# Weights of the first three units laid out by chunks of x, and squares placed behind the next casts

### What does this kernel compute?

```python
def rms_norm(x, g):
    y = x * lax.rsqrt(jnp.mean(x * x, axis=-1, keepdims=True) + EPS)
    return y * g

h = rms_norm(x, norm_g)
proj = jnp.einsum('bsd,de->bse', h, w_in)
q, k, v, g_attn, xr, g_lru, m_attn, m_lru = jnp.split(proj, split_points, axis=-1)
q, k = rms_norm(q, q_norm_g), rms_norm(k, k_norm_g)            # per head of 128
ya = moba_attention(q, k, v) * silu(g_attn)                    # block-sparse, causal
yb = rg_lru(causal_depthwise_conv(xr, ...), ...) * silu(g_lru) # a scan over the tokens
merged = sigmoid(m_attn) * (ya @ w_up_attn) + sigmoid(m_lru) * (yb @ w_up_lru)
x = x + merged @ w_out
x = x + (p @ w_ple) * sigmoid(rms_norm(x, ple_norm_g) @ w_ple_gate + b_ple_gate)
```

### Which lines change?

The slabs of units 0 to 2 hold their 48 blocks in the order of the chunks of x (chunk 0 for units 0, 1, 2, then chunk 1, and so on). TensorE takes them in that order, two to a piece, and waits for each chunk of x by itself. The loads are put in another order. In the scheduler's model the square of slab i waits for the cast of the next slab of x and for that of a weight slab. All three units count as ended with the last of the six slabs.

```diff
 def make_loads(slabs):
-    loads = [("x", 0), slabs[0], ("x", 1), slabs[1], ("x", 2), slabs[2], ("x", 3), slabs[3], ("x", 4), ("x", 5), ("x", 6), slabs[4], ("x", 7), slabs[5]]
+    loads = [("x", 0), slabs[0], ("x", 1), slabs[1], ("x", 2), slabs[2], ("x", 3), ("x", 4), slabs[3], ("x", 5), slabs[4],
+             ("x", 6), slabs[5], ("x", 7)]
     return loads + slabs[6:]
-FIRST_PIECES = [(0, 0), (0, 1), (1, 0), (1, 1), (0, 2), (2, 0), (0, 3), (1, 2), (2, 1), (1, 3), (2, 2), (2, 3), (0, 4), (0, 5), (1, 4), (0, 6), (1, 5), (2, 4), (0, 7), (1, 6), (2, 5), (1, 7), (2, 6), (2, 7)]
+FIRST_BLOCKS = [(k, u) for k in range(KC) for u in range(FIRST)]
+def first_blocks(slab, j):
+    _, n, s = slab
+    at = (s * FIRST + n) * HALF + j * PAIR
+    return [(j * PAIR + i,) + FIRST_BLOCKS[at + i] for i in range(PAIR)]
...
-            step("act", "x_sq", i, 1.07, [("act", "x_hi", i)] + ([("dve", "x_add", max(i - 4, 1))] if i >= 4 else []), 5.0)
+            step("act", "x_sq", i, 1.07, [("act", "x_hi", i), ("act", "hi", splits[1 + i // 2]), ("act", "x_hi", min(i + 1, XT_SLABS - 1))] + ([("dve", "x_add", max(i - 4, 1))] if i >= 4 else []), 5.0)
...
-        step("act", "lam", 0, 0.3, [("act", "x_hi", 0)], 8.0)
+        step("act", "lam", 0, 0.3, [("act", "hi", splits[2])], 8.0)
...
-            step("dve", "xr_take", n, 0.7, [("pe", "slab", ("unit", u, 1)), ("dve", "root", 0),
+            step("dve", "xr_take", n, 0.7, [("pe", "slab", ("unit", max(u, FIRST - 1), 1)), ("dve", "root", 0),
...
-        own = [(("unit", u, i // 4), i % 4) for u, i in FIRST_PIECES]
-        own += [(s, j) for s in splits[2 * FIRST:] for j in range(PIECES[s[0]])]
+        own = [(s, j) for s in splits for j in range(PIECES[s[0]])]
...
-                    needs.append(("dve", "x_lo", s * XT_SLABS // 2 + j))
+                    needs.append(("dve", "x_lo", max(k for _, k, _ in first_blocks(slab, j)) // PAIR))
...
+UNIT_END.update({u: UNIT_END[FIRST - 1] for u in range(FIRST)})
...
-                        if w == 0 and j < PAIR:
+                        if w == 0 and j == 0:
                             pe.wait_ge(w_first_split, 1)
-                        elif w == 0 or j == 0:
+                        elif j == (PAIR if w == 0 else 0):
                             wait_split(pe, w)
...
-                        if w == 0 and j == 0:
-                            pe.wait_ge(x_first, 1)
-                            unit_chunks(main[0][:, :], split, 0, [0])
-                            pe.wait_ge(x_split, 1)
-                            unit_chunks(main[0][:, :], split, 0, [1])
-                            continue
-                        if n < FIRST:
-                            pe.wait_ge(x_split, s * XT_SLABS // 2 + j + 1)
...
-                        mm = unit_chunks(main[n % 3][:, :], split, s, range(PAIR * j, PAIR * (j + 1)))
+                        if n < FIRST:
+                            for c, k, u in first_blocks(SLABS[w], j):
+                                pe.wait_ge(x_split if k % PAIR else x_first, k // PAIR + 1)
+                                mm = unit_chunk(main[u][:, :], split, c, k)
+                        else:
+                            for c in range(PAIR * j, PAIR * (j + 1)):
+                                mm = unit_chunk(main[n % 3][:, :], split, c, s * HALF + c)
...
+        if what == "unit" and n < FIRST:
+            for j in range(PIECES["unit"]):
+                for c, k, u in first_blocks(SLABS[w], j):
+                    kind, h = UNITS[u]
+                    w_slabs[row, :, c * P:(c + 1) * P] = w_in[k * P:(k + 1) * P, OFF[kind] + h * P:OFF[kind] + (h + 1) * P]
+            continue
```

More of the change, by code:

```diff
@@ L827, in _, with unit_chunk @@
         def _(pe):
[L828 to L836, removed]
+            def unit_chunk(dst, split, c, k):
+                hi = w_hi[:, split, c * P:(c + 1) * P]
+                lo = w_lo[:, split, c * P:(c + 1) * P]
+                pe.matmul(dst, hi, act[:, k, 0, :], start=k == 0, stop=False)
+                pe.matmul(dst, hi, act[:, k, 1, :], start=False, stop=False)
+                return pe.matmul(dst, lo, act[:, k, 0, :], start=False, stop=k == KC - 1)
             def group_slab(dst, slab, kind, k, last):
```

### What does the profiler show before the change?

The page is one execution under the profiler, slowest core; times in us unless marked ns, Lnnn a source line. Parts: engine busy times, 40 slices in busy tenths (PEclk is TensorE's granted clock), DMA queues, the critical chain, the costliest instruction groups (busy, mean ns, idle before and its releaser), DMA issues.

```text
span 486.8 us, 6661 instructions; the slowest of 8 cores (480.0 to 486.8 us)
## 1 busy us (share of the span) xinstructions
PE 465.0 (96%) x2233; PEld 272.0 (56%) x2233; DVE 187.1 (38%) x220; ACT 181.1 (37%) x229; POOL 55.9 (11%) x73
## 2 busy tenths in 40 slices
PE   6799999999999999999999999999999999999764
PEld 5687565555655556555556587536888853333110
DVE  2994647576855624154117121861221012011202
ACT  4971257557576545035034111653233110001100
POOL 1484023132330320000000000000000000000000
PEclk9999999999999999999999999999999999999999
DMA  7999998998998999999999997999999879999993
GB/s 212 308 287 334 314 290 289 326 303 249 303 323 280 292 304 290 321 341 345 311 330 345 347 302 243 342 313 349 333 322 329 303 211 315 283 338 344 341 323 135
DMA packets 41952, 148.15 MB, mean 304 GB/s; under 512 B 4672, under 2 KB 6080, under 8 KB 41920
## 3 DMA queue, kind: packets, MB, share of 16 engines
q1 hardware_dynamic: 41056, 146.94, 93.3%
q10 hardware_dynamic: 864, 0.79, 0.6%
HBM read 147.19 MB, written 0.52 MB: 303 GB/s over the span
## 4 chain that ended last, share of the span: by engine, by line
PE 84%; SPq 7%; DMA 5%; ACT 1%; DVE 1%; issue 1%; DVEq 0%; ACTq 0%
PE bank L843 30%; PE bank L833 13%; PE bank L835 12%; PE bank L834 12%; SPq L736 7%; DMA ring_stages<-w_slabs 4%; PE bank L855 3%; PE bank L868 3%; PE bank L856 3%; PE bank L857 3%; DMA stage<-w_slabs 2%; PE bank L883 1%; PE bank L965 1%; PE bank L967 1%; PE bank L966 1%
## 5 line engine op out<-in xcount | busy, mean ns | idle before, releaser
L833 PE MATMUL bank<-act,w_hl 128*128 128x512 f32 x256 | 103.1, 403 | 4.6 <-DVE w_hl L1188 1.8
L835 PE MATMUL bank<-act,w_hl 128*128 128x512 f32 x256 | 99.9, 390 | 0.0
L834 PE MATMUL bank<-act,w_hl 128*128 128x512 f32 x256 | 99.8, 390 | 0.0
L843 PE MATMUL bank<-stage,x_own 128*64 128x512 f32 x368 | 85.1, 598 | 0.0
L833 PEld LDWEIGHTS bank<-act,w_hl 128*128 128x128 f32 x256 | 48.0, 188 | 32.8 <-issue 23.6
L835 PEld LDWEIGHTS bank<-act,w_hl 128*128 128x128 f32 x256 | 48.1, 188 | 10.4
L834 PEld LDWEIGHTS bank<-act,w_hl 128*128 128x128 f32 x256 | 48.1, 188 | 9.4 <-issue 0.2
L843 PEld LDWEIGHTS bank<-stage,x_own 128*64 128x64 f32 x368 | 24.6, 136 | 47.8 <-issue 47.8
L1173 DVE TENSOR_TENSOR w_hl<-stage,w_hl 128x1024 fp32r<-128x1024 f32 x25 | 31.1, 1248 | 38.9 <-ACT w_hl L1021 38.9
L1021 ACT CAST w_hl<-stage 128x1024 fp32r<-128x1024 f32 x25 | 26.0, 1042 | 41.9 <-PE bank L835 22.9
L1161 ACT ACTIVATE px<-bank,stage 128x512 f32<-128x512 f32 x16 | 11.0, 687 | 41.9 <-PE bank L857 41.9
(11 more groups left out here) (245 smaller groups left out, 563.5 us busy)
## 6 DMA issues: line engine op xcount, KB each, us to landing
stage<-w_slabs SPq DMA_DIRECT2D x153, 512.0 KB, 10.4
lru_stages<-w_slabs SPq DMA_DIRECT2D x33, 512.0 KB, 15.2
late_stages<-w_slabs SPq DMA_DIRECT2D x21, 512.0 KB, 18.5
ring_stages<-w_slabs SPq DMA_DIRECT2D x11, 512.0 KB, 16.3
probs_stages<-w_slabs SPq DMA_DIRECT2D x8, 512.0 KB, 14.7
tok_stage<-w_slabs SPq DMA_DIRECT2D x7, 512.0 KB, 9.9
stage<-xT SPq DMA_DIRECT2D x6, 512.0 KB, 13.7
heads_stage<-w_slabs SPq DMA_DIRECT2D x5, 512.0 KB, 14.6
```

Of the source, the lines that this page charges most:

```text
L833: pe.matmul(dst, hi, act[:, k, 0, :], start=k == 0, stop=False)
L834: pe.matmul(dst, hi, act[:, k, 1, :], start=False, stop=False)
L835: mm = pe.matmul(dst, lo, act[:, k, 0, :], start=False, stop=k == KC - 1)
L843: mm = pe.matmul(dst[a * OWN:(a + 1) * OWN, :], own, slab[:, a * SEQ:(a + 1) * SEQ], start=k == 0, stop=last)
```

### How fast was the old version?

| what | before |
|---|---|
| median of 3 runs | 487.44 us (486.86 to 488.52) |
| time of the profiled execution | 488.37 us |
| its span (slowest core, core 1) | 486.8 us; the cores have 480.0 to 486.8 us |
| TensorE (PE) busy | 465.0 us, 96% |
| VectorE (DVE) busy | 187.1 us, 38% |
| ScalarE (ACT) busy | 181.1 us, 37% |
| DMA | 148.15 MB, mean 304 GB/s; main queue 93.3% of 16 engines' span |
| chain that ended last | PE 84%, DMA issue (SPq) 7%, DMA 5%, ACT 1%, DVE 1% |

### Did it help?

The edit hardly moved the run time (-0.41%).

| what | before | after |
|---|---|---|
| median of 12 runs | 487.37 us (486.07 to 489.07) | 485.88 us (484.24 to 486.60) |
| ratio after/before | | 0.9959, 95% interval 0.9947 to 0.9971 |
| time of the profiled execution | 488.37 us | 486.32 us |
| its span (slowest core) | 486.8 us (core 1) | 484.8 us (core 7) |
| TensorE busy | 465.0 us | 464.4 us |

The ratio puts the gain at 2.0 us (0.41% of 487.4 us); the forecast was 2.4 us. The medians alone differ by 1.5 us. In some executions of the experiments one die ran at a lower clock and took longer; the medians given there contain them, the ratios and the differences between kernels do not.

A forecast was written before the change was run, and what follows sets the result against it. The prediction took TensorE to be short of data at the start and full from 17 to 450 us, then the weight stream to set the end. Gains 1.7 + 1.1 = 2.8 us, 2.4 counted: 487.4 - 2.4 = 485.0 us, range 482.8 to 488.0.

The forecast's parts named there:

- two waits of TensorE near the start: Units 0 to 2: waits of 1.7 us for the second slab of x and 1.1 us for the second weight slab should go.
- 2.4 of 2.8 us: End of kernel: TensorE gains 2.8 us at the start; 2.4 us counted, as the shared weight stream may give only part.
- TensorE no longer runs out of blocks between its first block and 17 us: Start: six blocks instead of two carry TensorE from 10.75 to 14.9 us, eight to 16.3 us.
- The wait for the first weights stays: Start of units 0 to 2: TensorE's 1.8 us wait for the first weights remains.
- The second weight slab is ready in time with two squares behind its cast: ScalarE near the start: with two squares of 1.05 us behind its cast, the slab, ready at 16.5 us before, is in time.
- TensorE is full from 17 to 450 us: Middle of kernel: TensorE has no idle time and DMA has room, so the 2.8 us gained early carries through to 450 us.
- way to the other side: Near 45 us: late last square delays the norm, TensorE dry 4 us or static order costing as much; 488.9 us; slower 0.12.

### Why the prediction held, and the step that missed

The change lays the weights of units 0 to 2 out by chunks of x and puts squares on ScalarE behind the next casts. Forecast were 485.0 us and a gain of 2.4 us, from two waits of TensorE near the start, 1.7 us for the second slab of x and 1.1 us for the second weight slab, of which 2.4 of 2.8 us were to reach the end; measured were 485.88 us and a ratio of 0.9959, a gain of 2.0 us.

**The main cause of the outcome is the one forecast: TensorE no longer runs out of blocks between its first block and 17 us.** Before, its waits there and in the few microseconds behind (to 22 us) were 0.8 to 3.5 us on the eight cores, 2.5 us in the mean; in the profile after, none is left on any core. Two blocks for a slab of x could not cover the time to the next slab, six and eight can. That a shift of TensorE at this place reaches the end was tested by itself: with twelve extra matmuls of 0.23 us behind the first block (2.8 us), on a version with the small loads behind the eighth slab of x, the kernel took 488.2 instead of 485.8 us. That is 2.4 us by the medians and 2.1 us by the ratios to the kernel before. The forecast had counted 2.4 of 2.8 us. So the effect is shown in kind and about in size. But the total came out near the forecast partly by luck: 1.2 us of new waits were not in the sum, and the two profiles show only 1.4 us of earlier work in the mean of the cores at the first rows matmul (the first of the stage behind the units, near 330 us).

**The wait for the first weights stays.** It did, at 0 to 3.1 us depending on the core, since one slab of x and half a slab of weights are needed as before.

**The second weight slab is ready in time with two squares behind its cast.** It is: the cast started at 11.98 us on the slowest core after the change, and no wait followed. The 1.1 us that the forecast put down to this wait do not all hang on the squares. With the squares put back and the rest of the change kept, only 0.32 to 0.38 us of the wait returned, on six cores, because eight blocks already carry TensorE almost to the time at which that slab is split. The time nevertheless went to a ratio of 0.9982, 1.1 us above the whole change's (0.3 to 1.9 us by the intervals, from runs on different occasions), and the waits in its trace do not explain that: they are 1.0 us in the mean of the cores up to 66 us, against 1.2 us with the whole change. The squares alone, without the layout, gave a ratio of 0.9992 (0.9982 to 1.0003). By the middles of the intervals the two parts alone gave 0.9 and 0.4 us and the two together 2.0 us; how the gain splits between them is not settled.

**TensorE is full from 17 to 450 us: this step missed.** The forecast read it off one core of the kernel before and carried it over; two other cores of that kernel still waited 0.6 and 0.7 us at 21 us. After the change TensorE waited at 38 to 46 us on five of eight cores, for 0.9 to 2.8 us. The diff moves the eighth slab of x behind the last weight slab of the first six, and four small loads are issued right at that weight slab. So the eighth slab was issued at 13.87 instead of 9.06 us, landed 21 us later, and its cast began at 34.93 instead of 28.20 us (slowest core of each profile). The last weight slab of the six had been issued earlier, at 8.79 us, but its cast and its subtraction stand behind those of this slab of x on ScalarE (36.17 us) and VectorE (37.31 us), so TensorE waited for it, and then for the sum of squares for the norm. The forecast had this place as its way to the other side, dry near 45 us, with the late square as the reason and 4 us as the price. The slab's landing was the reason, and the largest price was 2.8 us plus 1.6 us, worked out from the granted clock, that TensorE lost by the lower clock behind it.

The Trainium skill, "DMA: Bandwidth & Descriptors", section "Queues, rings and completion order", says that each DMA engine takes the descriptors of a ring in their order; the trace agrees, as moving only the four small loads behind the slab of x brought its cast, which began between 29.7 and 36.0 us on the eight cores, to between 28.2 and 29.8 us.

**What the missed step cost.** The three cores without a late gap need 319.3 us from their first unit matmul to the first rows matmul; the five with one need 320.3 to 324.0 us; before it was 322.4 to 323.7 us on all eight, in which two cores have 3.0 and 1.4 us of a lower clock near the start. So the forecast's 2.8 us and more arrived in full on three cores, and on the worst three nothing did. But mending it did not pay at once: with the small loads behind the eighth slab of x these gaps were gone, and gaps of 0.6 to 2.2 us stood at 53 to 57 us on five cores, where the fourth unit's weights came late; the ratio was 0.9955 (0.9938 to 0.9972), as good as the change's own. With these weights loaded four places earlier too, no wait was left on any core up to 66 us. That kernel ran only on a chip that held two cores at a clock of 0.93 to 0.95, where the cores that set the time had no such gaps to lose; its ratio there was 0.9948 (0.9920 to 0.9976) and that of the change alone 0.9934 (0.9910 to 0.9957), so its worth at a full clock is open.

### What carries over to other kernels?

When data come in two streams that are multiplied together, lay the second out so that each piece of the first feeds as many blocks as it can: the work at hand then grows faster than the landings, and a start that is short of data fills itself. Before forecasting a new load order, look at what else is issued at the places that move, here four small loads tied to one slab by its number. An earlier TensorE meets the next landing in line, so price the second wait as well as the first, and read all cores: the one shown as slowest before need not be the one that pays after.

### What did the runs show of the hardware?

A gap of TensorE cost more than its length on some cores. In the changed kernel core 2 stood idle for 2.78 us up to 40.36 us, and the clock granted to it was then 0.57 of full speed in the mean of the 4 us from 40 us on, and 0.50, the lower level of 1.2 GHz, from 41 to 43 us (windows: busy us by engine, PE clock, DMA share, GB/s):

```profile
36.00:40.00 4.00, 1.59 (x8) 0.97 (x6) 3.21 (x3) 4.00 (x5) 3.44 (x6) 1.00 1.00 312
40.00:44.00 4.00, 3.64 (x9) 2.94 (x10) 3.90 (x4) 0.44 (x2) 2.05 (x2) 0.57 0.99 341
44.00:48.00 4.00, 4.00 (x25) 3.05 (x23) 3.12 (x3) 0.00 (x0) 0.00 (x0) 1.00 1.00 352
```

It fell in the same way on cores 6 and 7 (gaps of 2.1 us, and of 1.0 and 1.6 us), and not on cores 0 and 4 (gaps of 0.9 us, and of 0.3 and 1.1 us). With the gaps taken off, the three cores still needed 321.2 to 321.4 us from the first unit matmul to the first rows matmul where the others needed 319.3 to 319.7 us: the slower clock cost 1.5 to 2.1 us on top. The Trainium skill, "TensorE: Matmul & The Clock Gate", section "Part 1: The HAM clock gate", names 1.2 GHz and 2.4 GHz as the two levels, with the lower one after idleness; the trace agrees, with 0.50 and 1.00 of full speed and gaps of TensorE before each fall shown here.

The same fall followed the wait for the first weights on some cores, and which ones changed from profile to profile. In the kernel before it were cores 2 and 6, whose TensorE had waited 2.0 and 2.1 us; worked out from their granted clock, core 2 lost 3.0 us and core 6 1.4 us. Core 2 (windows as above):

```profile
12.00:14.00 2.00, 1.24 (x4) 0.55 (x3) 1.56 (x3) 2.00 (x5) 0.76 (x1) 0.50 0.98 305
14.00:16.00 2.00, 2.00 (x5) 1.57 (x6) 2.00 (x2) 2.00 (x4) 0.00 (x0) 0.50 0.87 291
```

In the profile of the changed kernel it was no core at that place, although cores 2, 4 and 7 had waited 2.3, 3.1 and 2.4 us. In those of four of the other versions (small loads moved, the same with twelve extra matmuls, squares put back, squares alone) it was two or three cores each, with the new layout as with the old. So its absence there is not shown to be the change's work, and a single profile can read too well or too badly by this.

The start of the first unit matmul varied from 8.3 to 11.7 us between cores and executions with the loads as they are, more than the whole gain.
